# Chunked recurrence of a hybrid layer stack: where the group work stands among the steps of the chain

## The diff under test

The code below is what changes.

- TensorE runs products(n) and transposes(n) back to back: group 0 behind chain step 0, groups 1 to 3 ahead of chain steps 2, 4 and 6. Before, products stood behind steps 0, 2, 4, 6 and transposes behind steps 1, 3, 5, 7.
- ScalarE's turned_out and VectorE's first_steps of groups 1 to 3 stand ahead of the chain's copies of steps 2, 4 and 6.
- The four normalization sums stood behind steps 1, 3, 5, 7. In turns with an inversion they are now behind steps 1, 5, 11, 15, and ScalarE's part is cut into six pieces at steps 2, 4, 6, 12, 14, 16.
- The last inverse is made in two steps (21: groups 2 and 3; 22: groups 0 and 1), and the copy of the first half of the output goes from step 12 to step 11.

```diff
--- before.py
+++ after.py
@@ -484,8 +484,20 @@
 
 
         S_FIRST, S_LEVELS, S_RESIDUAL, S_LAST = 9, 10, 20, 21
+        LAST_GROUPS = {S_LAST: (2, 3), S_LAST + 1: (0, 1)}
         GROUPS = [(0, 0), (1, 0), (0, 1), (1, 1)]
         TURNED = [3, 6, 10, 14]
+        SUMS_LATE = {1: (0, False), 5: (1, False), 11: (0, True), 15: (1, True)}
+        SUMS_EARLY = {1: (0, False), 3: (0, True), 5: (1, False), 7: (1, True)}
+        NORM_LATE = {2: ("center", 0), 4: ("square", 0), 6: ("center", 1), 12: ("rstd", 0), 14: ("square", 1),
+                     16: ("rstd", 1)}
+        NORM_EARLY = {2: ("center_square", 0), 4: ("rstd", 0), 6: ("center_square", 1), 8: ("rstd", 1)}
+
+        def sums_of(t):
+            return SUMS_LATE if t < PAIRS else SUMS_EARLY
+
+        def norm_of(t):
+            return NORM_LATE if t < PAIRS else NORM_EARLY
 
         def when(turn, last):
             return 0 <= turn < last
@@ -565,8 +577,7 @@
                     pe.wait_ge(R["front_loaded"][b], LOAD_Q * (t // 2 + 1))
                     pe.wait_ge(R["keys_loaded"], LOAD_BC * (t + 1))
                     if t:
-                        for h in range(2):
-                            pe.wait_ge(R["inverse_made"][h], 2 * t)
+                        pe.wait_ge(R["inverse_made"][1], 2 * t)
                 else:
                     if n == 2:
                         pe.wait_ge(R["back_loaded"][b], LOAD_Q * (t // 2 + 1))
@@ -582,6 +593,11 @@
                 a, g = GROUPS[n]
                 if n == 0:
                     pe.wait_ge(R["values_loaded"], LOAD_V * (t + 1))
+                    if t == 0:
+                        pe.wait_ge(s_free[0], U_OUT1 // 2)
+                        pe.wait_ge(s_free[1], U_OUT1 // 2)
+                    if t:
+                        pe.wait_ge(R["inverse_made"][0], 2 * t)
                 else:
                     pe.wait_ge(R["products_masked"], 4 * t + n)
                 for c in range(4):
@@ -654,9 +670,10 @@
                     both_heads(n, nixlod[a], inv2[a][:, 0], start=False, stop=False)
                     both_heads(n, nixd[a], inv2[a][:, 0], start=False).then_inc(R["e_summed"], 1)
 
-            def last_inverse(t):
-
-                for n, (a, g) in enumerate(GROUPS):
+            def last_inverse(t, groups):
+
+                for n in groups:
+                    a, g = GROUPS[n]
                     pe.wait_ge(R["e_copied"][n // 2], 2 * t + n % 2 + 1)
                     for c in range(4):
                         for hs in rows:
@@ -683,12 +700,19 @@
 
             def norm_sum(q, a, squares):
 
+                late = q + 2 < PAIRS
                 if not squares:
                     pe.wait_ge(R["y_bank_read"], 2 * q + 2)
-                    if q or a:
+                    if late and a:
+                        pe.wait_ge(R["y_squared"], 2 * q + 1)
+                    elif q or a:
                         pe.wait_ge(R["y_rstd_made"], 2 * q + a)
                     mm(bank[4][:], center[:], y0[:, a, :], start=True, stop=True).then_inc(R["centered"], 1)
                 else:
+                    if late and a:
+                        pe.wait_ge(R["y_rstd_made"], 2 * q + 1)
+                    elif late:
+                        pe.wait_ge(R["r0_copied"], 4 * (q + 3))
                     pe.wait_ge(R["y_squared"], 2 * q + a + 1)
                     mm(bank[4][:], head_mean[:], ysq[:], start=True, stop=True).then_inc(R["var_summed"], 1)
 
@@ -702,9 +726,9 @@
             pe.wait_ge(s_lfree, CI)
             for t in range(PAIRS + 1):
                 for s in range(3 * NCH):
-                    if t == 0 and s == 1:
-                        pe.wait_ge(s_free[0], U_OUT1 // 2)
-                        pe.wait_ge(s_free[1], U_OUT1 // 2)
+                    if when(t, PAIRS) and s in (2, 4, 6):
+                        products(t, s // 2)
+                        transposes(t, s // 2)
                     if when(t - 1, PAIRS):
                         chain(t - 1, s // 3, s % 3)
                     if t == PAIRS and s in OUT_BLOCKS:
@@ -712,20 +736,21 @@
                     if t == PAIRS and s in (20, 21):
                         x_back_turned(s - 20)
                     if when(t, PAIRS):
-                        if s < 8:
-                            (transposes if s % 2 else products)(t, s // 2)
-                            if t == 0 and s % 2:
-                                fill(4)
+                        if s == 0:
+                            products(t, 0)
+                            transposes(t, 0)
+                        elif s < 8 and s % 2 and t == 0:
+                            fill(4)
                         elif s == S_FIRST:
                             first_inverse(t)
                         elif S_LEVELS <= s < S_LEVELS + 10:
                             (newton_x if (s - S_LEVELS) % 2 else newton_v)(t, (s - S_LEVELS) // 2 + 1)
                         elif s == S_RESIDUAL:
                             residual(t)
-                        elif s == S_LAST:
-                            last_inverse(t)
-                    if when(t - 2, PAIRS) and s in (1, 3, 5, 7):
-                        norm_sum(t - 2, s // 4, s % 4 == 3)
+                        elif s in LAST_GROUPS:
+                            last_inverse(t, LAST_GROUPS[s])
+                    if when(t - 2, PAIRS) and s in sums_of(t):
+                        norm_sum(t - 2, *sums_of(t)[s])
 
             q = PAIRS - 1
             out_parts(2, 0, 2)
@@ -859,18 +884,36 @@
                 copy(y0[:, :, half * (T // 2):(half + 1) * (T // 2)],
                      bank[7][:].rearrange("p (a t) -> p a t", a=2)).then_inc(R["y_bank_read"], 1)
 
+            def norm_part(q, part, a):
+
+                if part.startswith("center"):
+                    act.wait_ge(R["centered"], 2 * q + a + 1)
+                    if q:
+                        act.wait_ge(R["y_finished"], 2 * q - 1 + a)
+                    o(copy(yc[a], bank[4][:]))
+                if part.endswith("square"):
+                    act.wait_ge(R["var_summed"], 2 * q + a)
+                    A(ysq[:], yc[a], ACT.Square).then_inc(R["y_squared"], 1)
+                if part == "rstd":
+                    act.wait_ge(R["var_summed"], 2 * q + a + 1)
+                    o(A(yr[a][:], bank[4][:], ACT.Ln, bias=eps[:, 1:2]))
+                    A(yr[a][:], yr[a][:], ACT.Exp, scale=-0.5).then_inc(R["y_rstd_made"], 1)
+
             for t in range(PAIRS + 2):
                 b, q = t % 2, t - 2
                 for s in range(3 * NCH):
+                    if when(t, PAIRS) and s in (2, 4, 6):
+                        turned_out(t, s // 2)
                     if when(t - 1, PAIRS):
                         recurrence_evac(act, 1, t - 1, s // 3, s % 3)
                     if s == 0 and when(q, PAIRS):
                         y_out(q, 1)
-                    if s == 12 and when(t - 1, PAIRS):
+                    if s == 11 and when(t - 1, PAIRS):
                         y_out(t - 1, 0)
                     if when(t, PAIRS):
-                        if s in (1, 3, 5, 7):
-                            turned_out(t, s // 2)
+                        if s == 0:
+                            turned_out(t, 0)
+                        elif s in (1, 3, 5, 7):
                             rounded(t, s // 2)
                         elif s == 8:
 
@@ -890,23 +933,12 @@
                             for n in range(2):
                                 act.wait_ge(R["e_summed"], 4 * t + n + 1)
                                 copy(w16[n][:, 0:4, :], heads(n)).then_inc(R["e_copied"][0], 1)
-                        elif s == S_LAST:
+                        elif s == S_LAST + 1:
                             for n in range(2):
-                                act.wait_ge(R["t_summed"], 4 * t + n + 1)
+                                act.wait_ge(R["t_summed"], 4 * t + n + 3)
                                 copy(tt[b][:, n, 0:4, :], heads(n)).then_inc(R["inverse_made"][0], 1)
-                    if when(q, PAIRS):
-                        if s in (2, 6):
-                            a = s // 6
-                            act.wait_ge(R["centered"], 2 * q + a + 1)
-                            if q:
-                                act.wait_ge(R["y_finished"], 2 * q - 1 + a)
-                            o(copy(yc[a], bank[4][:]))
-                            A(ysq[:], yc[a], ACT.Square).then_inc(R["y_squared"], 1)
-                        if s in (4, 8):
-                            a = s // 8
-                            act.wait_ge(R["var_summed"], 2 * q + a + 1)
-                            o(A(yr[a][:], bank[4][:], ACT.Ln, bias=eps[:, 1:2]))
-                            A(yr[a][:], yr[a][:], ACT.Exp, scale=-0.5).then_inc(R["y_rstd_made"], 1)
+                    if when(q, PAIRS) and s in norm_of(t):
+                        norm_part(q, *norm_of(t)[s])
                     then(t, s)
 
         def recurrence_vector(dve, o, out_weights):
```

(11 more changed lines are left out.)

## What the kernel has to compute

```python
def wkv7_scan(r, decay, k, v, kk, kka):
    def step(S, inp):
        r_t, w_t, k_t, v_t, kk_t, kka_t = inp
        sa = jnp.einsum('bhvk,bhk->bhv', S, kk_t)
        S = (S * w_t[:, :, None, :]
             - sa[..., None] * kka_t[:, :, None, :]
             + v_t[..., None] * k_t[:, :, None, :])
        y_t = jnp.einsum('bhvk,bhk->bhv', S, r_t)
        return S, y_t
    ...

def head_group_norm(y, w, b):
    mu = jnp.mean(y, axis=-1, keepdims=True)
    var = jnp.mean(jnp.square(y - mu), axis=-1, keepdims=True)
    yn = (y - mu) * lax.rsqrt(var + GN_EPS)
    bsz, t = y.shape[0], y.shape[1]
    return yn.reshape(bsz, t, D_INNER) * w + b
```

## Where the time went without the edit

| what | before |
|---|---|
| time, median of 3 executions | 2080.65 us (2079.68 to 2084.85) |
| the profiled execution | 2086.95 us, span 2085.2 us |
| granted TensorE clock over the span | 0.993 |
| busy over the span | PE 2000.9 us (96%), DVE 1395.0 (67%), ACT 1032.0 (49%), POOL 190.1 (9%) |
| products of the recurrence (L576) | first at 429.6 us, last at 756.8 us |
| first product of the inversion, turn 4 and turn 7 | 623.93 us and 762.13 us: 46.07 us a turn |

### Its profile

How to read it: one execution, slowest core, us unless ns; L and a number is a source line. 1 busy time by engine, 2 the same in 40 slices (tenths; PEclk the granted TensorE clock), 3 DMA queues, 4 the chain that set the end, 5 groups by cost and what they waited for, 6 DMA issues and landing times.

```text
span 2085.2 us, 40330 instructions
## 1 busy us (share of the span) xinstructions
PE 2000.9 (96%) x15310; PEld 1609.8 (77%) x15310; DVE 1395.0 (67%) x2240; ACT 1032.0 (49%) x1829; POOL 190.1 (9%) x214
## 2 busy tenths in 40 slices
PE   5999999988889899999999999999999999999998
PEld 4877777777777776888888888888667778888886
DVE  7788888886566564555554556799777776455455
ACT  6666666666677675333322323442675434233243
POOL 4230000021343222100000000000000000000000
PEclk9999999999999999999999999999999999999999
DMA  4445555562334312233333333333113323333332
GB/s 120 119 142 162 178 185 174 176 155 75 95 84 99 81 56 82 87 96 94 97 101 92 100 91 100 101 91 100 40 43 107 95 61 91 97 95 95 97 93 78
DMA packets 371367, 215.02 MB, mean 103 GB/s; under 512 B 52369, under 2 KB 349737, under 8 KB 371241
## 3 DMA queue, kind: packets, MB, share of 16 engines
q1 hardware_dynamic: 371032, 213.18, 35.1%
q10 hardware_dynamic: 208, 0.06, 0.0%
HBM read 181.68 MB, written 31.52 MB: 102 GB/s over the span
## 4 chain that ended last, share of the span: by engine, by line
PE 88%; ACT 5%; DVE 4%; issue 2%; DMA 1%; SPq 1%; ACTq 0%; DVEq 0%
PE bank L1948 24%; PE bank L1950 23%; PE bank L1949 23%; PE bank L599 2%; PE bank L576 2%; PE bank L613 1%; PE bank L550 1%; PE bank L509 1%; ACT inv L832 1%; PE bank L523 1%; PE bank L588 1%; PE bank L1138 1%; PE bank L542 1%; PE bank L690 1%; PE bank L591 1%
## 5 line engine op out<-in xcount | busy, mean ns | idle before, releaser
L1948 PE MATMUL bank<-xl,w_hi 128*128 128x512 f32 x1568 | 615.6, 393 | 3.5 <-DVE xl L2670 2.5
L1949 PE MATMUL bank<-xl,w_lo 128*128 128x512 f32 x1568 | 611.2, 390 | 0.0
L1950 PE MATMUL bank<-xl,w_hi 128*128 128x512 f32 x1568 | 610.9, 390 | 0.0
L1595 ACT ACTIVATE w_hi<-w_raw 128x1024 fp32r<-128x1024 f32 x278 | 293.1, 1054 | 481.4 <-PE bank L1950 476.9
L2239 DVE TENSOR_TENSOR w_lo<-w_raw,w_hi 128x1024 fp32r<-128x1024 f32 x278 | 342.2, 1231 | 48.7 <-ACT w_hi L1595 40.1
L1948 PEld LDWEIGHTS bank<-xl,w_hi 128*128 128x128 f32 x1568 | 294.5, 188 | 76.6 <-issue 9.9
L1950 PEld LDWEIGHTS bank<-xl,w_hi 128*128 128x128 f32 x1568 | 294.8, 188 | 61.8
L1949 PEld LDWEIGHTS bank<-xl,w_lo 128*128 128x128 f32 x1568 | 294.7, 188 | 60.6 <-issue 0.5
L1948 PE MATMUL bank<-xh,w_hi 128*128 128x512 f32 x448 | 182.8, 408 | 12.2 <-DVE xh L2244 11.9
L1950 PE MATMUL bank<-xh,w_hi 128*128 128x512 f32 x448 | 175.2, 391 | 0.0
L1949 PE MATMUL bank<-xh,w_lo 128*128 128x512 f32 x448 | 175.0, 391 | 0.0
(11 more groups left out here) (385 smaller groups left out, 3084.5 us busy)
## 6 DMA issues: line engine op xcount, KB each, us to landing
w_raw<-in_a_w_in SPq DMA_DIRECT2D x64, 512.0 KB, 4.2
w_raw<-in_b_w_in SPq DMA_DIRECT2D x64, 512.0 KB, 4.1
w_raw<-in_w_ffn_up SPq DMA_DIRECT2D x42, 512.0 KB, 3.9
w_raw<-in_w_in SPq DMA_DIRECT2D x36, 512.0 KB, 3.8
w_raw<-in_a_w_out SPq DMA_DIRECT2D x16, 512.0 KB, 3.8
w_raw<-in_b_w_out SPq DMA_DIRECT2D x16, 512.0 KB, 3.7
w_raw<-in_w_ffn_down SPq DMA_DIRECT2D x16, 512.0 KB, 3.7
d_g<-sq SPq DMA_DIRECT2D x16, 256.0 KB, 2.2
```

Source lines behind the costliest of these rows:

```text
L1595: A(w_hi[0:rows, slot, 0:nkb, 0:ncol], w_raw[0:rows, slot, 0:nkb, 0:ncol], ACT.Copy).then_inc(s_hi, units)
L1948: mm(outp, wh, xlo, start=start, stop=False)
L1949: mm(outp, wl, xhi, start=False, stop=False)
L1950: return mm(outp, wh, xhi, start=False, stop=stop)
```

## Measured

The kernel needs nearly the same time, 0.35% more.

| | before | after |
|---|---|---|
| time, median of 6 executions | 2081.45 us (2079.68 to 2084.85) | 2089.45 us (2087.68 to 2089.89) |
| ratio after/before | | 1.0035, 95% interval 1.0022 to 1.0048 |
| span of the profiled execution | 2085.2 us | 2088.2 us |
| steps 0 to 8 of a turn | 20.31 us | 21.79 us |
| of it, TensorE waits for copies | 1.27 us | 4.01 us |

What follows compares the result with a forecast made beforehand. TensorE was taken to bound the recurrence. Waits of 3.8 us more a turn less 1.3 us of gains give 2.5 us, over seven turns about 17 us; the forecast was 2096 us, range 2070 to 2113 us.

Steps and rivals of the forecast that it cites:

- the filled time between chain steps: Recurrence: what counts is how much of TensorE's time between two chain steps is still filled; the change takes no work away.
- The waits behind steps 2, 4, 6, 7 and 8: TensorE, with nothing behind these steps, waits 1.35, 1.5, 0.85, 0.55 and 0.8 us: 5.05 us a turn against 1.3 before.
- this term: Added TensorE waits behind the bare chain steps: 3.8 us more a turn.
- The gains in the inversion's steps: Split last inverse, earlier output copy and two moved normalization sums together save 1.3 us a turn.
- the forecast's terms: Half the last inverse behind step 22 fills 0.45 us before L550; the earlier output copy removes 0.29 us before L509.
- the late sums: Two normalization sums, 1.02 us each, moved into the inversion, cover perhaps 0.5 us of small waits there.
- only change places: The normalization sums themselves, 1.02 us each, were said to move without changing the work.
- The seventh turn: Seven turns have both chain and groups, each 2.5 us longer, about 17 us together.
- The rival: ScalarE, relieved of 3.3 us of normalization, keeps up; a turn gains about 1 us, 2073 us; chance of faster 0.20.
- worse: Steps 2, 4, 6: ScalarE turns the group out (0.60 and 0.77 us) before the chain's two state copies (0.50 us).

## Review

### Why the prediction was right, and where it was off

**Main cause.** The change makes the kernel slower by 8 us (ratio 1.0035, 2081.45 to 2089.45 us) because TensorE waits longer, in the first nine steps of each turn of the recurrence, for ScalarE's copy of the chain's result: 4.01 us a turn, where before it waited 1.27 us in these steps, 1.07 of them for that copy. The products and transposes of three groups went ahead of steps 2, 4 and 6, so TensorE has nothing to do behind these steps while ScalarE still turns the group out (1.27 to 1.32 us) and only then copies for the chain. With this group work alone put back, the kernel took 0.9992 of the time before, so 9 us come from it. With 23 us of matmuls that change no result added into those waits the time didn't grow (1.0028 of the time before, against 1.0035 without them), and the waits fell from 4.01 to 1.37 us a turn, so it is waiting and not TensorE's work.

**What bounds the stretch.** The prediction called TensorE the bound and the filled time between chain steps the measure. That held for the kernel before, where TensorE waits 1.27 of 20.31 us. After, in these nine steps, the bound is largely the alternation of TensorE and ScalarE; the added matmuls show it.

**The waits behind steps 2, 4, 6, 7 and 8.** They were forecast at 1.35, 1.5, 0.85, 0.55 and 0.8 us, 5.05 in all, and came out at 1.03, 1.29, 0.69, 0.51 and 0.49, 4.01 in all. The mechanism, the place and the releaser of each are as forecast, and a wait behind step 8 was there before as well (1.07 us). The size was off: this term was put at 3.8 us a turn more and measured 4.01 - 1.27 = 2.74. The prediction took the durations of the turned copies end to end, 0.60 + 0.77 us, where in the trace the second begins 0.5 us after the first (at 653.75 and 654.25) and the state copy 1.17 us after the first, and it charged step 8 too much.

**The gains in the inversion's steps.** Forecast at 1.3 us a turn, they measured 1.67 - 0.2 = 1.47 us of waits. With the last inverse in two steps and the earlier output copy as the only changes the kernel took 0.9971 of the time before, 6 us less, where the forecast's terms (0.45 and 0.29 us in seven turns) give 5.2. What the prediction gave the late sums here, perhaps 0.5 us a turn, is borne out in this place: with these two parts alone 0.6 to 0.8 us of waits are left, with the late sums beside them 0 to 0.2.

**The late normalization sums.** The prediction said that these sums "only change places", and this was its weakest step. They are filler: where the group work stands as before, moving them away leaves waits of 0.9 us behind step 4 (0.2 before) and 0.8 us behind step 7 (none before) and costs 2 to 4 us (0.9971 of the time before without the move, 0.9992 with it). Where the group work is moved, ScalarE and TensorE have no room for all of them in the first steps, and moving two away gains much, about 19 us by subtraction: the group move without it took 1.0153 of the time before, 32 us over it. So the parts don't add up. The group move costs 32 us by itself and 9 us in company, and the forecast, which summed terms, came near to the second because it followed the waits of one full schedule, with the sums already moved.

**The sum.** By waits a steady turn is 2.74 - 1.47 = 1.27 us longer, and the six turns that also carry a norm make 7.6 us, near the measured 8. The seventh turn, the first with a chain, was counted too but gains and loses nothing: its waits are 5.33 us before and 5.36 after. A second reading agrees. From the first product of the recurrence to the first product of the inversion in the last of these turns it is 332.5 us before and 333.4 after; without the idle time of kind "issue" (11.3 and 5.1 us in this stretch) it is 321.1 and 328.3, 7.2 us more. Both readings take that idle time as no part of the change. For this speaks that the two traces with the most of it, before (12.6 us) and the last inverse and output copy alone (13.5 us), are of executions 5.5 and 3.3 us above the median of their kernels; it isn't shown beyond that.

The prediction had 2.5 us in seven turns, 17 us, and 2096 us, which is 15 us over its 2080.65 us and a little less than its own sum. So the measured change is half of the forecast; 2089.45 us lies in the range, which held gains as well as losses. Its largest chance, 0.62, went to slower by over 0.3%: the ratio of 1.0035 is on that side, but its interval (1.0022 to 1.0048) reaches to both sides of 1.003, so that side isn't shown.

Left open is a smaller thing: apart from waits, steps 0 to 8 take 17.8 us after, where 19.04 less two sums of 0.96 us leaves 17.1. With the group work put back but the sums late they take 17.5 us, so more than half of these 0.7 us comes with the late sums. About a third comes back in the inversion's steps (23.49 - 0.2 us of work after, 23.28 - 1.67 and two sums of 0.96 before, in the turns without idle time of kind "issue"). The clock moved both ways: steps 0 to 8 had 0.97 to 0.98 in three of the six turns after, 1.00 in all before, while the inversion's steps of five turns had 0.88 to 1.00 before and 0.93 to 1.00 after.

**The rival.** The way to the other side was that ScalarE, relieved of the norm, keeps up and bare steps cost little. The relief was real, as the 25 us between the group move alone and the whole change show (some 6 of them belong to the last inverse and the output copy), but it didn't remove the waits: the turned copies alone (0.60 and 0.77 us) are longer than the chain's own work on TensorE (0.7 us).

**Could another place of the copies have helped?** With ScalarE's turned copies and VectorE's first masks put behind the chain's copies the kernel took 1.0080, with transposes and turned copies put behind them 1.0060. Each time the waits moved to other steps, 1.8 us behind step 7, and in the first case a lower granted clock (0.93 to 0.94 in these steps, in four of six turns) cost more than the added waits. The prediction's word "worse" for the copies standing ahead was wrong in this sense: with TensorE's new order that place is the better one.

The Trainium skill, in "Perfetto Trace Analysis", section "Optimizing Scalar/DVE Operations", advises to break up instructions where ScalarE or VectorE isn't saturated but causes bubbles elsewhere. The trace has that situation: ScalarE is busy for 32.61 of 47 us and still ends all five waits. No run here tried smaller copies.

### What to carry to other kernels

In a chain that alternates between engines, as this one does, a filler on the main engine is worth the time of what the other engines have ahead of their next link. Pair the two: behind each link, list the work of every engine up to its own next link, and the longest list less the filler is about the wait: here, from the end of the transposes, 1.17 us of turned copies and 0.5 us for the state against 0.7 us of the chain's own matmuls gave 1.03 us. Pieces that only "change places" are filler too, so a schedule has to be walked through whole, not summed from parts. To learn whether an engine's waits are real, add work without effect into them and see if the time stays. And look at the granted clock of the stretches beside the waits, as a schedule with longer waits can lose more to the clock than to the waits.

### What was not expected of the hardware

- A float32 matmul shows as two records in the trace. The 16 that were added gave 32 records and took 1.10 to 1.15 us, twice the estimate made from counting records as matmuls.
- Added TensorE work changed nothing else either: the granted clock over the span was 0.993 with it and 0.992 without.
- With ScalarE's turned copies and VectorE's first masks behind the chain's copies, TensorE waited 1.82 us behind step 7 (busy for 0.03 of the 1.8 us up to 673.5 us), and then the granted clock was 0.51, about the 1.2 GHz level, over 2.8 us; a phase of the chain took 0.69 us there, and 0.45 at full clock. Not every wait of this kind was followed by it: in the turn from 604.6 us the clock stayed at 1.00 behind the same wait of 1.82 us, and had fallen to 0.54 behind one of 1.31 us. What decides it stays open.
- The idle time of kind "issue" in the recurrence differed much between the profiled executions of the kernels (12.6 us before, 5.6 us after). It comes in pieces of up to 2.4 us and has no releaser; what it is stays open.
